# Pooling sums, bank use and residual additions rearranged in a transformer layer on eight cores

**Profile.** How to read it: one execution, slowest core, us unless ns; L and a number is a source line. 1 busy time by engine, 2 the same in 40 slices (tenths; PEclk the granted TensorE clock), 3 DMA queues, 4 the chain that set the end, 5 groups by cost and what they waited for, 6 DMA issues and landing times.

```text
span 838.4 us, 14303 instructions; the slowest of 8 cores (832.8 to 838.4 us)
## 1 busy us (share of the span) xinstructions
PE 744.6 (89%) x4740; PEld 409.4 (49%) x4740; DVE 466.5 (56%) x700; ACT 369.0 (44%) x628; POOL 262.8 (31%) x269
## 2 busy tenths in 40 slices
PE   0368999976579999999788999999999999999997
PEld 0224555544234444455547446555555555544443
DVE  3036852453746755654344578888888888311111
ACT  3047656863354444432544464555555555200000
POOL 2224500611001110024343633644444444223322
PEclk9999999986689999999899999999999999999999
DMA  9998863983953997629576960964443333313111
GB/s 189 153 243 260 164 89 51 143 108 41 158 111 53 132 121 104 68 23 192 138 101 124 177 102 7 147 86 54 52 52 56 50 45 49 54 50 89 75 65 61
DMA packets 92955, 84.66 MB, mean 101 GB/s; under 512 B 7378, under 2 KB 84050, under 8 KB 92884
## 3 DMA queue, kind: packets, MB, share of 16 engines
q0 software_dynamic: 79664, 68.76, 55.8%
q1 hardware_dynamic: 13220, 14.99, 5.7%
HBM read 128.89 MB, written 10.49 MB: 166 GB/s over the span
## 4 chain that ended last, share of the span: by engine, by line
PE 74%; DMA 12%; ACT 4%; issue 4%; DVE 3%; POOL 2%; POOLq 0%; DVEq 0%; ACTq 0%
PE ps L840 17%; PE ps L857 13%; PE ps L844 9%; PE ps L751 7%; DMA sb_xin<-xp 5%; PE ps L764 3%; DMA sb_xres_p<-xp 3%; PE ps L640 2%; DMA sb_ring<-w_mod 2%; DMA sb_ring<-w_np 2%; PE ps L730 2%; PE ps L615 2%; PE ps L629 2%; PE ps L715 2%; PE ps L777 2%
## 5 line engine op out<-in xcount | busy, mean ns | idle before, releaser
L1048 DVE SCALAR_TENSOR_TENSOR sb_tab<-ps,sb_cvec,sb_tab 128x510 f32<-128x510 f32 (+1 forms) x264 | 196.2, 748 | 30.9 <-ACT sb_tab L1032 11.4
L840 PE MATMUL ps<-sb_hT_p,sb_ring 128*128 128x512 bf16 x704 | 155.9, 379 | 0.8 <-DVE sb_tab L1048 0.8
L1032 ACT ACTIVATE sb_tab<-ps,sb_cvec 128x512 f32<-128x512 f32 x132 | 102.3, 778 | 94.6 <-PE ps L840 61.5
L500 POOL TENSOR_TENSOR sb_actT<-sb_tab 128x512 bf16<-128x512 f32 x66 | 83.9, 1272 | 135.9 <-ACT sb_tab L1013 135.9
L857 PE MATMUL ps<-sb_ring,sb_actT 128*128 128x512 bf16 x528 | 114.1, 379 | 0.0
L840 PEld LDWEIGHTS ps<-sb_hT_p,sb_ring 128*128 128x128 bf16 x704 | 68.6, 98 | 79.4 <-issue 1.3
L857 PEld LDWEIGHTS ps<-sb_ring,sb_actT 128*128 128x128 bf16 x528 | 51.7, 98 | 62.1
L844 PE MATMUL ps<-sb_hT_s,sb_ring 128*128 128x258 bf16 x704 | 81.0, 273 | 1.0 <-DVE sb_tab L1048 1.0
L844 PEld LDWEIGHTS ps<-sb_hT_s,sb_ring 128*128 128x128 bf16 x704 | 68.3, 97 | 14.7 <-issue 1.3
L960 ACT ACTIVATE sb_PT<-ps 128x514 bf16<-128x514 f32 (+1 forms) x72 | 44.3, 615 | 60.5 <-PE ps L715 60.1
L1040 DVE TENSOR_TENSOR sb_ybuf<-ps,sb_GF 128x512 f32<-128x512 f32 x24 | 16.6, 691 | 95.7 <-PE ps L857 95.7
(11 more groups left out here) (179 smaller groups left out, 1073.8 us busy)
## 6 DMA issues: line engine op xcount, KB each, us to landing
sb_ring<-w_mod POOLq DMA_DIRECT2D x12, 1024.0 KB, 19.2
sb_ring<-w_up POOLq DMA_DIRECT2D x22, 512.0 KB, 9.0
sb_ring<-w_in POOLq DMA_DIRECT2D x18, 512.0 KB, 13.1
sb_xres_p<-xp POOLq DMA_DIRECT2D x8, 512.0 KB, 17.9
sb_ring<-w_down POOLq DMA_DIRECT2D x4, 1024.0 KB, 9.5
yp<-sb_ybuf SPq DMA_DIRECT2D x16, 256.0 KB, 2.0
sb_ring<-w_in POOLq DMA_DIRECT2D x3, 1024.0 KB, 20.5
sb_xring<-xs POOLq DMA_DIRECT2D x6, 512.0 KB, 35.2
```

Source lines behind the costliest of these rows:

```text
L500: e.tensor_tensor(out=dst, in0=tab[:, s, 0, :], in1=tab[:, s, 1, :], op=ALU.mult).then_inc(*inc("act.T", k))
L840: i = e.matmul(ps[:, b, :], lhsT=r[:, kc, o0:o0 + 128], rhs=hT_p[:, kc, t * 512:(t + 1) * 512], start=kc == 0, stop=kc == 7)
L1032: e.activation(out=dst, in_=src, func=AF.Identity, scale=cvc[:, ch, 1:2], bias=cvc[:, ch, 3:4]).then_inc(*inc("cv.%s0" % nm, k))
L1048: return e.scalar_tensor_tensor(out=out, in0=a, scalar=s, in1=b, op0=op0, op1=op1)
```

**Timings so far.**

- median of 3 runs: 840.05 us (839.76 to 841.74)
- the profiled execution: 839.97 us, span 838.4 us on its slowest core
- TensorE busy: 744.6 us (89%)
- VectorE busy: 466.5 us (56%)
- ScalarE busy: 369.0 us (44%)
- GpSimd busy: 262.8 us (31%)
- DMA queue of GpSimd: 55.8% of 16 engines' span

**Reference program.**

```python
def _layer(x, cond, attend, ...):
    sa, ca, ga, sf, cf, gf = _modulation(cond, w_mod, b_mod)
    h = _modulated_norm(x, norm_mix_g, sa, ca)
    p, q, k, v, gp, gn = _mixer_inputs(h, w_in, q_norm_g, k_norm_g)
    na = attend(q, k, v)
    pool = _pool_mixer(p, pool_w, pool_scale)
    x = x + ga * _merge(pool, na, gp, gn, w_pool_proj, w_na_proj, w_o)
    h = _modulated_norm(x, norm_ffn_g, sf, cf)
    x = x + gf * _conv_ffn(h, w_up, ffn_conv_w, ffn_conv_b, w_down)
    return x, k, v

def _pool_mixer(p, w_pool, s_pool):
    ...
    for gi, w in enumerate(POOL_WINDOWS):   # 2, 4, 8, 16: one window for each group of 128 channels
        ...
        groups.append((seg[:, hi] - seg[:, lo]) / cnt - pf[:, :, sl])
    pooled = jnp.stack(groups, axis=2).astype(p.dtype)
    mixed = jnp.einsum("blgc,gcd->blgd", pooled, w_pool).reshape(B, L, D_POOL)
    return mixed * s_pool

def _merge(pool_out, na_out, gp, gn, w_pool_proj, w_na_proj, w_o):
    a = pool_out @ w_pool_proj
    b = na_out @ w_na_proj
    return (jax.nn.sigmoid(gp) * a + jax.nn.sigmoid(gn) * b) @ w_o
```

**Patch.** The pooling sums run all context groups first and then all latent groups, two pieces a step instead of one in the Q plan and two instead of three in the sample plan. The transposes of cached keys follow the pooling projection, in the bank of R, and the projection's two pairs of banks change their order. The value product before the last pooling projection comes ahead of it. The first bias table is loaded ahead of two gate units, behind an earlier wait. Reciprocal roots of the second norm are taken for groups of four tiles (NR), with the scaling (NX) behind them. The two residual additions move from GpSimd to VectorE, right behind the gate's product.

```diff
@@ -86,7 +86,7 @@
     return [("C", (kind, g, n)) for n in range(g + 1)] + [("CE", (kind, g))]
 
 
-POOLS = [("p", 0), ("p", 1), ("p", 2), ("s", 0), ("s", 1), ("s", 2), ("p", 3), ("s", 3)]
+POOLS = [(kind, g) for kind in "ps" for g in range(4)]
 
 
 def _q_plan():
@@ -101,13 +101,16 @@
             out.append(("S", (j, b)))
             if j < 3:
                 out.append(("Q", (j + 1, b)))
-            else:
-                out.append(("CK", b))
             if pend:
                 out.append(pend)
             pend = ("R", (j + 1, b)) if j < 3 else None
+            if (j, b) == (3, 3):
+                out.append(("PV", done))
+                done = None
             if j == 3 or b % 2:
                 out.append(proj.pop(0))
+            if j == 3:
+                out.append(("CK", b))
             elif b == 2:
                 out.append(("MOD", 6 + j))
             if j == 3 and b == 2:
@@ -116,8 +119,8 @@
                 out.append(("PV", done))
             done = (j, b)
             if j == 1 and b == 3 or j >= 2:
-                out += chain[:1]
-                chain = chain[1:]
+                out += chain[:2]
+                chain = chain[2:]
     return out + [("PV", done)], chain
 
 
@@ -143,7 +146,7 @@
         return [("P" + m, (oc, t, i)) for i in range(0, 6 if m in "BD" else 2, 2)] + [("M" + m, (oc, t))]
 
     dense = []
-    dense += pieces("B", 0, 0) + pieces("D", 0, 0) + pieces("C", 0, 0) + [("X", 0)] + pieces("B", 0, 1) + [("X", 1)] + pieces("D", 0, 1) + [("X", 2)] + pieces("C", 0, 1)
+    dense += pieces("B", 0, 0) + pieces("D", 0, 0) + pieces("C", 0, 0) + pieces("B", 0, 1) + [("X", 0)] + pieces("D", 0, 1) + [("X", 1), ("X", 2)] + pieces("C", 0, 1)
     dense += [("X", 3)] + pieces("A", 0, 0) + pieces("A", 0, 1)
     for oc in range(1, 8):
         if oc in (2, 3):
@@ -159,8 +162,8 @@
     out, spent, av, div = [], 0, 0, []
     for i, s in enumerate(steps):
         out.append(("AS", s))
-        out += chain[:3]
-        chain = chain[3:]
+        out += chain[:2]
+        chain = chain[2:]
         while dense and spent < total * (i + 1) / len(steps):
             spent += COST[dense[0][0]]
             out.append(dense.pop(0))
@@ -184,10 +187,13 @@
 
 
     S = lambda oc, names: [("S" + n, oc) for n in names]
-    out = S(0, "BDAC") + S(1, "BD") + [("U", "g10")] + S(1, "AC") + [("WO", 0), ("WO", 1)] + [("U", "res%d" % t) for t in range(4, 8)] + [("NQ", 0), ("WO", 2), ("NQ", 1), ("WO", 3), ("NQ", 2)] + S(2, "BD")
-    out += [("NQ", 3)] + S(2, "AC") + [("T2", (0, 0))] + S(3, "BD") + [("U", "g11"), ("T2", (0, 1))] + S(3, "AC") + [("U", "pn1"), ("T2", (0, 2)), ("WO", 4), ("T2", (0, 3)), ("WO", 5)]
-    out += S(4, "BD") + [("NQ", 4), ("WO", 6), ("NQ", 5)] + S(4, "AC") + [("WO", 7), ("NQ", 6)] + S(5, "BD") + [("U", "up0"), ("NQ", 7)] + [("U", "res%d" % t) for t in range(8, 12)] + S(5, "AC") + S(6, "BDAC") + S(7, "BDAC")
-    out += [("T2", (1, i)) for i in range(4)] + [("U", "up1"), ("WO", 12), ("U", "up2"), ("WO", 8), ("NQ", 12), ("WO", 9), ("NQ", 8), ("WO", 10), ("NQ", 9), ("WO", 11), ("NQ", 10), ("NQ", 11)]
+    R = lambda a, b: [("NR", (a, b))] + [("NX", k) for k in range(a, b + 1)]
+    out = S(0, "BDAC") + S(1, "BD") + [("U", "g10")] + S(1, "AC") + [("WO", 0), ("WO", 1)] + [("U", "res%d" % t) for t in range(4, 8)] + [("NQ", 0), ("WO", 2), ("NQ", 1), ("WO", 3), ("NQ", 2)]
+    out += S(2, "BD") + [("NQ", 3)] + S(2, "AC") + R(0, 3) + S(3, "BD") + [("U", "g11")] + S(3, "AC") + [("U", "pn1"), ("T2", (0, 0)), ("WO", 4), ("T2", (0, 1)), ("T2", (0, 2)), ("WO", 5), ("T2", (0, 3))]
+    out += S(4, "BD") + [("NQ", 4), ("WO", 6), ("NQ", 5)] + S(4, "AC") + [("WO", 7), ("NQ", 6)] + S(5, "BD") + [("U", "up0"), ("NQ", 7)] + [("U", "res%d" % t) for t in range(8, 12)] + S(5, "AC")
+    out += S(6, "BDAC") + R(4, 7) + S(7, "BDAC") + [("T2", (1, i)) for i in range(4)] + [("U", "up1"), ("WO", 12), ("U", "up2"), ("WO", 8), ("NQ", 12)] + R(12, 12)
+    for k in range(8, 12):
+        out += ([("WO", k + 1)] if k < 11 else []) + [("NQ", k)] + R(k, k)
     return out
 
 
@@ -281,7 +287,7 @@
     psb = ps.bitcast(BF16)
     one = lambda *bs: [(b,) for b in bs]
     banks = Turns(mod=one(0, 1, 2, 3), t0=one(4, 5, 6, 7), main1=one(0, 1, 2, 3, 4), x5=one(5), tr=one(6, 7),
-                  Q=one(2, 1, 0), R=one(6), PP=one(3), PS=[(2, 3), (0, 1)], S=[(4, 5)], O1=one(7), O2=[(6, 7)],
+                  Q=one(2, 1, 0), R=one(6), PP=one(3), PS=[(0, 1), (2, 3)], S=[(4, 5)], O1=one(7), O2=[(6, 7)],
                   main=one(0, 1, 2, 3), pair=[(0, 1), (2, 3)], trip=[(0, 1), (2, 3), (4, 5)],
                   uPa=one(0, 2), uPg=one(1, 3), uSa=[(4, 5)], uSg=[(6, 7)], dn=one(0, 1, 2, 3, 4, 5, 6, 7))
     ring = Turns(**{"ring%d" % i: one(i) for i in range(NRING)})
@@ -427,15 +433,18 @@
             if n >= 2:
                 e.wait_ge(*at("AS.mm", (j - 1, t, 8)))
             else:
-                e.wait_ge(*(at("S.mm", (3, 3)) if t == 0 else at("PV.mm", (3, 3))))
+
+                e.wait_ge(*(at("S.mm", (2, 3)) if t == 0 else at("S.mm", (3, 3))))
+                if t:
+                    e.wait_ge(*at("PV.mm", (3, 2)))
             w = sum(_step_width(t, k) for k in range(4, 9))
             e.dma_start(out=EB[:, t, :, 0:w], in_=eb_d[j, t, :, :, 0:w]).then_inc(*dma("EB%d" % t, (j, t)))
 
         pn_unit("p", 0, 0)
         mod_unit(9, 3)
+        eb_load(0, 0)
         g_unit("p", 0, 0, 1)
         g_unit("p", 0, 1, 3)
-        eb_load(0, 0)
         row_unit(0, 0, 4)
         row_unit(0, 1, 2)
         eb_load(0, 1)
@@ -453,16 +462,11 @@
             if step == "U":
                 by_name[k[0]](*k[1:])
 
-        def xadd(key, xr, tmp):
-            e.wait_ge(*at("O1.ga", key))
-            e.tensor_tensor(out=xr, in0=xr, in1=tmp, op=ALU.add).then_inc(*inc("O1.x", key))
-
         place = (4, 3, 2, 1, 0)
 
         def up_unit(i):
             unit(("up", i), place[i % 5], [(lo, wup[:, :, i * 256:(i + 1) * 256]), (hi, wup[:, :, DFF + i * 256:DFF + (i + 1) * 256])], ("up.g", (2 * i + 1, 2)))
 
-        n = 0
         for step, k in late_plan:
             if step == "U":
                 if k == "g10":
@@ -475,15 +479,6 @@
                     res_load(int(k[3:]))
                 else:
                     up_unit(int(k[2]))
-            elif step == "WO":
-                e.wait_ge(*(at("xhalo") if k == 12 else at("xr%d" % k)))
-                for j in range(2):
-                    cols = slice(j * 512, (j + 1) * 512)
-                    if k == 12:
-                        xadd((k, j), xhalo[:, cols], otmp[0:2, n % 3, :])
-                    else:
-                        xadd((k, j), xres_p[:, k, cols] if k < 8 else xres_s[:, k - 8, cols], otmp[:, n % 3, :])
-                    n += 1
         row_unit(1, 0, 1)
         row_unit(1, 1, 0)
         dn_units = [(j, u) for j in range(2) for u in range(3)]
@@ -511,13 +506,6 @@
             for gr in range(3):
                 if j == 0 and gr == 2:
                     dn_unit(1, 2)
-                for oi in range(4):
-                    k = (j, gr, oi)
-                    n = 12 * j + 4 * gr + oi
-                    yb = ybuf[:, n % 6, :]
-                    xr = xres_p[:, 4 * gr + oi, j * 512:(j + 1) * 512] if gr < 2 else xres_s[:, oi, j * 512:(j + 1) * 512]
-                    e.wait_ge(*at("dn.gf", k))
-                    e.tensor_tensor(out=yb, in0=yb, in1=xr, op=ALU.add).then_inc(*inc("dn.y", k))
 
 
     def pe_engine(e):
@@ -658,7 +646,7 @@
                 i.then_inc(*inc("S.mm", k))
             elif step == "CK":
                 r = ready(("ck",))
-                b = take("Q", ("CK", k), ("ck.KT", k))
+                b = take("R", ("CK", k), ("ck.KT", k))
                 for j in range(4):
                     for o in range(2):
                         i = e.transpose(psb[64 * o:64 * o + 64, b, j * 128:(j + 1) * 128], r[:, j, o * 256 + k * 64:o * 256 + (k + 1) * 64], identB[:, :])
@@ -977,8 +965,6 @@
             e.wait_ge(*at("O1.x", (c, 0)))
             e.wait_ge(*at("O1.x", (c, 1)))
             e.activation(out=out, in_=x_ap, func=AF.Square, scale=1.0 / 32, accum_out=st_n[0:m, c % 8:c % 8 + 1]).then_inc(*inc("n.sq", (2, c)))
-            e.wait_ge(*at("n.sq", (2, c)))
-            rsqrt(st_n[0:m, c % 8:c % 8 + 1], st_n[0:m, c % 8:c % 8 + 1], eps1[0:m, :], "n2", c)
 
         def norm2_ev(g, i):
             if i % 2:
@@ -994,7 +980,13 @@
             m.then_inc(*inc("hT.act", (2, g, i)))
 
         for step, k in late_plan:
-            if step == "NQ":
+            if step == "NR":
+                for c in range(k[0], k[1] + 1):
+                    e.wait_ge(*at("n.sq", (2, c)))
+                m = 2 if k[0] == 12 else 128
+                st = st_n[0:m, k[0] % 8:k[1] % 8 + 1]
+                rsqrt(st, st, eps1[0:m, :], "n2", k[1])
+            elif step == "NQ":
                 if k == 12:
                     norm2_sq(12, xhalo[:, :], xhh[:, :], 2)
                 else:
@@ -1252,11 +1244,17 @@
```

(15 more changed lines are left out.)

**Estimate beforehand.** The prediction took TensorE's idle time and lowered clock around the start of attention as the main cost, with TensorE solidly busy from there to the output projection. 840 - 20 - 1 - 0.5 gave about 818.5; predicted 819 us, range 807 to 831.

**Outcome.** Run time went down by 3.0%.

The changed kernel takes 814.39 us (813.85 to 815.45, 4 runs) against 839.90 us (837.77 to 841.74, 4 runs): a ratio of 0.9699, with a 95% interval of 0.9673 to 0.9724, or 25.5 us less. The profiled execution took 814.15 us, its slowest core 812.6 us. In some runs of the experiments cores of one die ran at a lower granted clock and the kernel took 7 to 130 us longer; the comparisons leave such runs, or such cores of a profile, out, which leaves one timed run of four for the kernel with the additions on GpSimd (the others 825.8 to 827.6 us), one of four for the old sums (829.9 to 834.0 us), one of five for the old banks (836.6 to 839.8 us) and two of four for the late part alone (847.7 and 958.5 us).

What follows compares the result with a forecast made beforehand.

Steps and rivals of the forecast that it cites:

- the stretch between the Q projections and attention: End of the Q stage and start of attention, 180 to 250 us: less TensorE idle time and faster clock, 20 us.
- the late plan: Output projection: additions leave GpSimd, grouped roots and later transposes remove a wait, VectorE's extra work counts against it; 1 us.
- the last addition: At the kernel's end: the addition gets shorter, about 0.5 us off 1.26 us.
- 14 us of idle time: Around the start of attention: about 14 us of TensorE's 21.2 us of idle time would go.
- 6 us of clock: Same stretch: matmuls of 38.8 us would take 25.4 us at full clock; 6 of those 13.4 us counted.
- the 8.6 us that TensorE waited behind the pooling sums: Start of attention: group 1's pooling matrix product waits 8.6 us; nine more pieces of sums move into the Q stage.
- the 9.0 us of the banks: Pooling projection's waits on shared banks: 5.4 us for cache-key evacuation, 3.6 us for the last Q evacuation.
- the 3.13 us of the transposes for normalized rows: Output projection: grouped roots and later transposes remove this 3.13 us wait.
- VectorE's second operation: Output projection: VectorE takes two operations for each product and blocks on late residual loads, so only 1 us counted.
- a faster link: Output projection: the addition leaves GpSimd, where it takes 1.26 us, for VectorE.
- the rival forecast of 845 us: Doubled pooling steps and additions waiting for residual loads on in-order VectorE delay Q and projection banks: 845 us; slower 0.06.

Runs made afterwards that it cites:

- the late part alone: The kernel before with only both residual additions on VectorE, grouped roots and later transposes; Q plan and sample plan as before: 830.28 and 834.39 us.

**Why the prediction was right, and where its terms were off.**

The forecast was 819 us, with 20 us from the stretch between the Q projections and attention, 1 us from the late plan and 0.5 us from the last addition. Measured were 814.4 us against 839.9 us; the direction and the range held. The gain has two main causes. Giving the latent pooling projection and the cached-key transposes PSUM banks that come free sooner brings 10.1 us (with only these undone in the changed kernel, the time from the first Q projection to the output projection went from 238.8 to 248.9 us). Taking the second norm's roots for four tiles at once brings 8.2 us (with the root of each tile put back, the late plan, which is the output projection with the second norm, went from 84.4 to 92.6 us and the kernel from 814.4 to 821.3 us). The order of the pooling sums comes behind them up to the output projection, with 2.5 us; the whole kernel lost 8.3 us without it (822.7 us), in one run, and the rest of that loss is not explained.

**The stretch up to the output projection, forecast 20 us.** It gave 17.6 us on the median core (256.4 to 238.8 us), so the term was nearly right, partly by luck: it was made of 14 us of idle time and 6 us of clock, and over the 60 us that the forecast counted (180 to 240 us on core 5) idle time fell by 10.2 us (21.2 to 11.0 us) and what the clock cost by 9.3 us (13.4 to 4.1 us, an estimate from the 27.27 and 21.73 us of matmuls at clocks of 0.85 and 1.00). One size was too high, the other too low. The waits named were the right ones: TensorE's 8.6 us wait behind the pooling sums fell to 0.6 us, and the 3.6 and 5.4 us in which the projection waited until the Q projections and the cached keys had been read out of its banks fell to 2.2 us and nothing.

**What of it each part would bring, mis-sized.** The forecast set the 8.6 us that TensorE waited behind the pooling sums beside the 9.0 us of the banks, and had the sums go into the Q projections' stage, where VectorE was said to have room. With the old order of the sums put back in the changed kernel only 2.5 us were lost (238.8 to 241.3 us). Nine more pieces in the Q plan made its projections 1.1 us longer (50.5 to 51.6 us) and let TensorE wait 3.4 us for VectorE to empty a bank of attention and 1.9 us for a bank of a projection; attention won 12.3 us by it (148.9 to 136.6 us), and the way there cost 9.5 us more (50.5 + 20.8 to 51.6 + 29.2 us). With the old banks the same sums were worth more, 6.1 us: the late part of the change alone, with both undone, took 255.0 us to that point, and with only the banks undone 248.9 us. The banks brought 13.7 us with the old sums (255.0 to 241.3 us) and 10.1 us with the new ones. The kernel with both undone also lacks the earlier value product and bias load, which were not tried alone, so the 6.1 and 13.7 us contain what these bring.

**The clock, forecast 6 us of 13.4.** Of the 13.4 us by which matmuls at a clock of 0.63 and 0.69 ran longer than at full clock, the forecast counted 6 us as gained. The clock follows the gaps. With only the order of the projection's two bank pairs put back, TensorE waited 5.3 us on every core ahead of the first projection, and the way to the output projection was 7.2 us longer. With both bank changes undone, a projection of 1.98 us took 3.71 us behind a gap of 4.98 us, at a granted clock of 0.50, against 1.00 for the same group in the changed kernel, which is the step from 2.4 to 1.2 GHz. In the stretch from 215 to 240 us the granted clock went from 0.69 to 1.00. That part is the sums' more than the banks': with only the banks undone it stayed at 1.00 on core 5, with only the sums undone it was 0.87, and with both undone 0.71. The forecast counted idle time and clock as separate terms; they come and go together, and no run took one away without the other. The Trainium skill, in "TensorE: Matmul & The Clock Gate", Part 1, says that idleness throttles the array and activity releases it; the timeline with the 4.98 us gap agrees.

**The late plan, forecast 1 us, measured 9.9 us: the term that failed.** The step was to take one wait, the 3.13 us of the transposes for normalized rows, and to charge VectorE's second operation against it. The cost before was not in one wait. These are TensorE's waits from the first output projection to the channel sub-layer in the kernel before, on core 5, and VectorE's scalings of the context tiles there with the idle time ahead of them:

```profile
PE ps L814 <- DMA sb_ring<-w_np: 3.2, 1, 3.2
PE ps L788 <- DVE sb_xh L1044: 3.1, 1, 3.1
PE ps L803 <- DVE sb_th2b L1048: 1.8, 1, 1.8
PE ps L814 <- ACT sb_th2a L1009: 1.5, 1, 1.5
PE ps L803 <- DVE sb_otmp L1048: 1.3, 1, 1.3
...
```

```profile
L1044 DVE TENSOR_SCALAR sb_xh<-sb_xres_p,sb_st_n 128x1024 bf16<-128x1024 f32 x8 | 6.9, 868 | 20.5 <-ACT sb_st_n L868 20.5
```

ScalarE loaded a table nine times, going between the one for the root and the one for the tanh of the gates (1.28 us each), VectorE, in order, stood 20.5 us before the scalings, and the gates' products and TensorE's banks behind them came late. TensorE's waits add up to 13.0 us, with a clock of 0.96. Grouped, there are five table loads, 0.5 us of standing, 2.5 us of TensorE's waits and a clock of 1.00 on the same core. The late part put alone into the old kernel shortened the late plan from 94.3 to 85.0 us, so it does not live on the earlier start. The Trainium skill, in "ScalarE: Activation LUTs", Rules for kernel authors, asks to group functions by table set. Its section "What ACT_TABLE_LOAD costs" gives 1283 ns for a load, which the rows show, and about 1380 ns of drain for each switch, which they do not: one load of the kernel before ends at 392.80 us and the next operation starts at 392.82 us, and ahead of it ScalarE had been idle for 0.07 us.

**The move of the additions.** The forecast expected a faster link, 1.26 to 0.69 us, held back by VectorE's standing for residual loads. Both are there, and they leave no difference in the late plan's time: with these additions back on GpSimd it took 84.3 us against 84.4 us. On core 3 VectorE stood 5.48 us for a residual tile and TensorE 3.5 us for the product behind it, which with GpSimd was a wait of 3.3 us for a late weight. This standing is part of what the rival forecast of 845 us rested on; core 3's late plan took 88.0 us with it and 87.5 us without. Late loads spread the cores either way: the late plan takes 82.5 to 89.2 us on the eight of them, and 82.2 to 87.6 us with the additions back on GpSimd. The move gained 1.5 us at the head of the channel sub-layer (238.6 to 237.1 us), where the last tiles are normalized sooner. The whole kernel shows no gain from it, as the one run with these additions on GpSimd took 813.1 us. The tail behind the down-projection's start became 0.6 us shorter, where 0.5 us had been forecast for the last addition.

**What to carry to other kernels.**

Look at who frees a bank before asking how fast the engines are: up to the output projection two swapped pairs of banks were worth 7.2 us here and the re-timing of a whole chain of VectorE work 2.5 us, and a gap of 5 us ahead of a stage was paid again at half clock. Put small roots that alternate with another table's function into groups, and keep their consumers out of the way until the group is done: the waits they make on an in-order engine are scattered, so add up the idle time before all of them and not the longest one. Work that is moved from one busy stage into another is worth only the difference; count what waits behind it in the place it goes to.

**What the runs showed of the hardware that was not expected.**

The same element-wise addition of two 128x512 f32 tiles in SBUF took 0.69 us on VectorE and 1.26 us on GpSimd, and the move of the 26 additions of the output projection did not change the late plan by more than 0.1 us. The cores of one program came apart with a single load: the residual tiles' DMAs are issued in the same order on all of them, and VectorE stood 1.54 us for one on core 5 and 5.48 us on core 3, with a median from issue to landing of 22.1 and 24.3 us; core 3's late plan took 88.0 us and core 5's 82.8 us. All eight cores of the changed kernel follow this: 0.9 to 1.8 us of such standing goes with 82.5 to 82.8 us, and 2.7 to 5.5 us with 85.9 to 89.2 us. On one of the latter TensorE also waited 2.5 us for a weight.
